# Differential attention: in even steps the output projection's piece moves from the step's end to between the scores and the turned differences

## The diff under test

In even steps 24 to 34 (`at` is 1 or 3) the same piece of the output projection is issued behind the scores and before the turned differences and the heads, instead of behind the heads. The matmuls and the other engines' programs are the same, as are the odd steps.

```diff
                 turn_o(j, 1)
             if j >= 1 and at == 0:
                 out_piece(j - 1, 3, 0)
+            if 0 <= j < NT and at % 2:
+                out_piece(j, at - 1, 0)
             if n < N + 2:
                 turn_diff(n - 2)
             if n >= 3:
                 heads(n - 3)
-            if 0 <= j < NT:
-                if at == 1:
-                    out_piece(j, 0, 0)
-                if at == 3:
-                    out_piece(j, 2, 0)
         j = NT - 1
         turn_o(j, 0)
         out_piece(NT - 2, 3, 0)
```

## The program it belongs to

```python
for q0 in range(0, s, Q_BLOCK):
    ...
    p = jax.nn.softmax(jnp.where(mask, sc, -jnp.inf), axis=-1)
    p = p.reshape(b, DIFF_HEADS, 2, Q_BLOCK, q1)
    a = p[:, :, 0] - lam * p[:, :, 1]
    outs.append(jnp.einsum("bhqk,bhkd->bhqd", a.astype(v.dtype), vb))
o = jnp.concatenate(outs, axis=2)
o = rmsnorm(o, sub_norm) * (1.0 - lambda_init)
o = jnp.transpose(o, (0, 2, 1, 3)).reshape(b, s, DIFF_HEADS * 2 * DIFF_HEAD_DIM)
return o @ w_o
```

## Baseline

| what | value |
|---|---|
| median of 3 runs | 1918.79 us (1918.54 to 1918.83) |
| profiled execution, its own time | 1916.91 us |
| its span in the profile | 1915.1 us |
| TensorE busy | 1894.4 us, 99% of the span |
| VectorE, ScalarE, GpSimd busy | 805.0, 717.3, 554.2 us |
| chain that ended last | TensorE 95% of the span |
| granted TensorE clock, mean | 0.999 |

### One profiled run, no edit

The page is one execution under the profiler, slowest core; times in us unless marked ns, Lnnn a source line. Parts: engine busy times, 40 slices in busy tenths (PEclk is TensorE's granted clock), DMA queues, the critical chain, the costliest instruction groups (busy, mean ns, idle before and its releaser), DMA issues.

```text
span 1915.1 us, 29421 instructions
## 1 busy us (share of the span) xinstructions
PE 1894.4 (99%) x11978; PEld 1641.1 (86%) x11978; DVE 805.0 (42%) x1240; ACT 717.3 (37%) x1124; POOL 554.2 (29%) x332
## 2 busy tenths in 40 slices
PE   9999999999999999999999999999999999999998
PEld 7888788888888887887679999999999877888886
DVE  6465552200000006866741110100101776999996
ACT  5332232332222224357640001000000655878785
POOL 4466663365545544423321001010010100201010
PEclk9999999999999999999999999999999999999999
DMA  9523223233233232311119989888888787999993
GB/s 346 183 78 99 67 96 102 79 110 99 88 104 94 94 112 68 108 45 45 56 41 399 373 308 343 290 291 304 300 301 308 273 285 262 411 408 392 376 392 143
DMA packets 283561, 396.21 MB, mean 207 GB/s; under 512 B 12736, under 2 KB 190912, under 8 KB 283424
## 3 DMA queue, kind: packets, MB, share of 16 engines
q1 hardware_dynamic: 279488, 381.67, 56.7%
q0 software_dynamic: 3936, 12.62, 1.7%
HBM read 374.48 MB, written 21.08 MB: 207 GB/s over the span
## 4 chain that ended last, share of the span: by engine, by line
PE 95%; DVE 1%; ACT 1%; issue 0%; DMA 0%; DVEq 0%; ACTq 0%; POOLq 0%; SPq 0%
PE ps L2201 17%; PE ps L2208 8%; PE ps L2265 6%; PE ps L2267 6%; PE ps L2266 6%; PE ps L425 6%; PE ps L427 6%; PE ps L426 6%; PE ps L443 3%; PE ps L445 3%; PE ps L444 3%; PE ps L572 2%; PE ps L574 2%; PE ps L573 2%; PE ps L461 1%; PE ps L460 1%
## 5 line engine op out<-in xcount | busy, mean ns | idle before, releaser
L1306 POOL TENSOR_TENSOR w_lo<-raw,w_hi 128x1024 fp32r<-128x1024 f32 (+2 forms) x193 | 386.4, 2019 | 346.6 <-ACT w_hi L1001 346.5
L2052 DVE TENSOR_TENSOR s_lo<-s_raw,s_hi 128x1024 fp32r<-128x1024 f32 x264 | 318.8, 1248 | 43.7 <-ACT s_hi L2462 36.2
L2462 ACT ACTIVATE s_hi<-s_raw 128x1024 fp32r<-128x1024 f32 x264 | 272.9, 1060 | 70.0 <-PE ps L2267 46.3
L1001 ACT ACTIVATE w_hi<-raw 128x1024 fp32r<-128x1024 f32 x158 | 163.4, 1043 | 188.0 <-PE ps L445 115.6
L2804 DVE TENSOR_TENSOR hid<-ps,silu_g 128x160 f32<-128x160 f32 x88 | 28.6, 325 | 410.0 <-ACT silu_g L2422 409.8
L425 PE MATMUL ps<-act_a_hi,w_hi 128*128 128x512 f32 x512 | 199.7, 390 | 0.0
L426 PE MATMUL ps<-act_a_lo,w_hi 128*128 128x512 f32 x512 | 199.4, 389 | 0.0
L427 PE MATMUL ps<-act_a_hi,w_lo 128*128 128x512 f32 x512 | 199.3, 389 | 0.0
L2585 POOL TENSOR_TENSOR sum_rows<-sum_rows,y_rows_sb 128x1024 f32<-128x1024 f32 (+1 forms) x12 | 28.6, 2386 | 576.5 <-ACT y_rows_sb L2427 322.4
L2422 ACT ACTIVATE silu_g<-ps 128x160 f32<-128x160 f32 x88 | 26.7, 303 | 447.7 <-PE ps L2201 447.7
L2201 PE MATMUL ps<-xT,w_gate 128*128 128x132 f32 x1408 | 172.9, 276 | 0.5 <-DMA w_up<-in_moe_w_up 0.5
(11 more groups left out here) (464 smaller groups left out, 3161.3 us busy)
## 6 DMA issues: line engine op xcount, KB each, us to landing
w_gate<-in_moe_w_gate SPq DMA_DIRECT2D x44, 1024.0 KB, 5.4
w_up<-in_moe_w_up SPq DMA_DIRECT2D x44, 1024.0 KB, 8.6
w_down<-in_moe_w_down SPq DMA_DIRECT2D x44, 1024.0 KB, 10.5
s_raw<-in_moe_w_gate SPq DMA_DIRECT2D x44, 1024.0 KB, 8.0
s_raw<-in_moe_w_up SPq DMA_DIRECT2D x44, 1024.0 KB, 8.0
s_raw<-in_moe_w_down SPq DMA_DIRECT2D x44, 1024.0 KB, 7.9
raw<-in_even_w_in SPq DMA_DIRECT2D x42, 512.0 KB, 3.8
raw<-in_attn_w_qkv SPq DMA_DIRECT2D x24, 512.0 KB, 3.7
```

Source lines behind the costliest of these rows:

```text
L1001: act.activation(w_hi[:, u % HL_SLOTS, 0:size(u)], raw[:, u % RAW_SLOTS, 0:size(u)], ACT.Copy).then_inc(hi_done, 1)
L1306: ins = pool.tensor_tensor(w_lo[:, u % HL_SLOTS, cut], raw[:, u % RAW_SLOTS, cut], flat(w_hi[:, u % HL_SLOTS, cut]), ALU.subtract)
L2052: return eng.tensor_tensor(s_lo[u % S_HL][:], s_raw[u // 2 % S_RAW][:, u % 2, :], s_hi[u % S_HL][:].bitcast(F32), ALU.subtract)
L2462: act.activation(s_hi[u % S_HL][:], s_raw[q % S_RAW][:, u % 2, :], ACT.Copy).then_inc(s_high, 1)
```

## On the chip

Run time stayed within half a per cent, up by 0.32%.

The kernel with the change took 1924.6 us (median of 8 runs, 1923.72 to 1925.46); the kernel before took 1918.49 us beside it (8 runs, 1917.86 to 1919.11). The ratio is 1.0032, 95% interval 1.0024 to 1.0041: 6.1 us slower. The two profiled spans differ by 7.6 us, because the execution of before that was profiled (1916.91 us) lies 1.6 us under that kernel's median; what follows therefore goes by distances inside the steps and by medians.

A forecast was written before the change was run, and what follows sets the result against it. TensorE was taken as on the path, each step paced by a loop through VectorE and ScalarE. Steps 24 to 30 (+2.0), 32 (+1.0) and 34 (+1.9) sum to +4.9 us, taken as 4.7: 1923.5 us, range 1921.6 to 1924.6.

The forecast's parts named there:

- steps 24 to 30: Scores hide part of each moved piece, but the heads copy and norm come later: +0.4, +0.4, +0.9 and +0.3, together +2.0 us.
- step 32: No scores to hide behind; its piece waits for the bank freed at 945.11, so the next piece starts later: +1.0 us.
- step 34: Its piece waits for the low part ending at 951.40, so the rotation starts at 955.1 instead of 953.19: +1.9 us.
- the loop through VectorE and ScalarE: Around the change it paces each step: the rotation waits for the norm, which VectorE runs after copying out the heads product.
- Behind the loop: After the changed steps TensorE has no gap, so nearly all of the +4.9 us reaches the end, taken as 4.7 us.
- The rival that would have left 2 us: Steps 24 to 30 absorb their pieces, heads-copy waits vanish: about 2 us, 1920.8 us, not slower by the bound; same had 0.31.

## Review

### Why the prediction was right in its mechanism and too small in its sum

The main cause: a piece of the output projection that stands ahead of the turned differences and the heads makes VectorE's copy of the heads, and so the norm and the next rotation (`turn_o`, L639, which transposes the normed heads), later by up to one piece, and the piece itself has inputs that VectorE has not finished. Of the 6.1 us that the kernel lost, moving the four pieces of steps 24 to 30 alone cost 1.75 us, and moving those of steps 32 and 34 alone 4.2 us. Steps 24 to 30 have scores ahead of the piece and steps 32 and 34 have none; that it is the scores that keep the early loss small was not tested by itself. The waits can be read directly: TensorE stands still for 2.20 us in step 32 until VectorE has added the tile before and so freed the bank, for 1.16 us in step 34 until the low part is made, and for 1.04 us before each of three rotations. What made the loss larger than the forecast is the clock behind the first of these waits: 1.6 us at half of the full clock, which the forecast had put at nothing.

**The size.** Forecast were +4.7 us and 1923.5 us, with a range of 1921.6 to 1924.6 us. Measured were +6.1 us and 1924.6 us, the upper end of the range; from the 1918.79 us that the forecast started at, +6.1 us would be 1924.9. In a profiled execution of the change in which the clock stayed full, the rotation behind step 34 came 4.65 us late, and in the one with half clock 6.27 us: the sum of 4.9 us was near for full clock and lacked the half clock.

**Direction and path: right.** The forecast was slower, because the loop through VectorE and ScalarE paces TensorE there. The waits that it took away (2.1 us of heads waiting for the copy of the heads before them) came back larger as waits for the low part, the bank and the norm (8.7 us, against 3.6 us of all these waits before).

**Step 34, forecast +1.9 us: right.** With all pieces but that of step 32 moved, the kernel took 1921.57 us, and with those of steps 24 to 30 alone 1919.61 us: 1.96 us (1.81 between their traces). The piece started 0.06 us behind the low part, as the sum had it.

**Steps 24 to 30, forecast +2.0 us: right in sum, not in its parts.** Alone they cost 1.75 us. In the trace the rotation of step 25 is on time, that of step 27 is 0.44 us late, that of step 29 still 0.49, and that of step 31 1.78 us. So steps 24, 26, 28 and 30 cost about 0, 0.4, 0 and 1.3 us by themselves, where 0.4, 0.4, 0.9 and 0.3 had been estimated. The heads of step 28 are copied 1.47 us later on VectorE, and its row minima, the exponentials and the low part that follow are each 1.48 us later; this late low part then holds up the piece of step 30 by 0.62 us.

**Step 32, forecast +1.0 us: right as far as it goes, and the step that failed.** The wait itself cost what was forecast: with TensorE kept busy during it the whole change cost 4.7 us, and without the piece of step 32 3.7 us, so the piece costs 1.0 us at full clock. (The next piece started at 947.00 us in the kernel before, where the forecast had 946.96; this changes nothing.) But the sum priced what follows at full rate, 1.42 us for the piece and 1.35 us for the turned differences and the heads. In the profiled execution these took 1.92 and 2.41 us, because the granted clock stood at 0.50 (1.2 GHz) behind 2.20 us in which TensorE had stood still. The forecast's own times held this idle stretch: the heads ahead of the piece end at 941.89 + 1.06 = 942.95 us in the kernel before, and the forecast let the piece start at 945.17. It put no price on the clock behind it. The page "TensorE: Matmul & The Clock Gate" of the Trainium skill, section "What's actually happening", says that the clock of TensorE (PE) is set "based on how busy the PE has been recently". The trace agrees in that the granted clock was 0.50 behind the idle stretch and 1.00 again from 951 us on, when TensorE had been busy since 946.58; that the same stretch left the clock full in two other executions no run here explains.

**Size of the missing term.** The half clock cost 1.6 us in the trace (5.83 instead of 4.22 us from the piece of step 32 to the next rotation). It does not come in every execution: where the changed kernel was measured first, its eight runs lay 5.2 to 7.0 us above the median of the kernel before, and in a second measurement on another occasion three of seven lay 4.4 to 4.6 us above it and four 6.1 to 6.6. With 8 matmuls on constants put into the wait, the ten runs lay 4.6 to 5.6 us above it. That the slower runs are those with half clock is inferred; one execution of each measurement was profiled.

| part | forecast, us | by medians, us | from | in the traces, us |
|---|---|---|---|---|
| steps 24 to 30 | 2.0 | 1.75 | moved alone, 1919.61 against 1917.86 | 1.82 |
| step 34 | 1.9 | 2.0 | 1921.57 - 1919.61 | 1.81 |
| step 32, the wait | 1.0 | 1.0 | +4.74 with the wait filled, less +3.71 without step 32 | 1.02 |
| step 32, half clock behind the wait | none | 1.4 | +6.11 of the change alone, less +4.74 with the wait filled | 1.62 |
| sum | 4.9, taken as 4.7 | 6.1 | 1924.6 against 1918.49 | 6.27 |

Each part is the difference between one kernel and the next, so both sums close by construction; what they show is the size of each part. The last two differences between medians are taken between runs on different occasions, each against its own runs of the kernel before; on one and the same occasion the change took 1923.93 us and the change with the wait filled 1922.61 us, 1.3 us apart. The traces are one execution of each measurement, compared by the lag of the rotation behind step 34; the price of the wait is there taken at full clock, 4.65 us for all pieces less 3.63 us without that of step 32.

**Behind the loop TensorE runs without a gap, so nearly all of it reaches the end: right.** The lag of the rotation behind step 34 is 6.27 us in the trace, and the first expert matmuls start at 1012.49 instead of 1006.55, which on the common clock of the two traces is 6.3 us.

**The rival that would have left 2 us,** full absorption by steps 24 to 30 with the heads' waits vanishing behind pieces, fell: those steps cost 1.75 us by themselves. The heads' waits (four, of 0.25 to 0.99 us) did vanish, but TensorE now waited for the norm three times for 1.04 us, where it had waited twice, for 0.70 and 0.49 us.

**What stays open.** Why the clock falls behind the same 2.2 us of idleness in some executions and not in others was not tried.

### What to carry to other kernels

To fill an engine's wait with independent work, first ask what the work itself waits for: a piece that needs the product of the very engine that the wait was for only moves the wait, and what stands behind it in the fixed order can become later by as much as its length. Steps at the end of a pipeline, where the covering work has run out, are to be costed one by one; here two of six steps made more than two thirds of the loss. And where a change opens an idle stretch of some 2 us on TensorE, price what follows at both clock levels: here it cost 1.6 us more in one execution and nothing more in two.

### What was not expected of the hardware

A single stretch of 2.20 us without matmuls was followed by about 3.4 us at a granted clock of 0.50 in one profiled execution, while stretches of 2.19 and 2.21 us in two others were followed by a full clock. With 1.95 us of matmuls on constants in that stretch, which left 0.43 us of idleness, the clock stayed full in the profiled execution.
